# Moving the gate-over-sum product of eight attention units from VectorE to ScalarE

## The chip, the cores and the metric

The kernel runs on the 8 NeuronCores of one Trainium2 chip. The metric is the device time of the slowest core in microseconds (us), the median of repeated executions. Every core runs the same program on its own 64 of the 512 tokens; the cores don't talk to each other.

## The reference

The reference is one layer with two branches. The part that matters here is the attention branch: 8 heads of 64, ALiBi bias, and three attentions per head (compressed, selected, window) whose results are weighted by sigmoid gates. With 512 tokens the selected blocks are all visible blocks, so that selected and window attention are both causal attention over all keys, each with its own keys, values and gate:

```
s = jnp.einsum('bqhgd,bkhd->bhgqk', qb, kb).astype(jnp.float32) * ATTN_SCALE - slopes[:, :, None, None] * dist
p = masked_softmax(s, mask)
...
o = g[:, :, 0] * o_cmp + g[:, :, 1] * o_slc + g[:, :, 2] * o_win
```

The kernel multiplies each row of exponentials by one number, the gate divided by the sum of the row, before it is multiplied with the values. That number is the factor of this change. The other branch is a gated linear recurrence (LRU) over 512 channels; both branches are normalised, gated, projected by `w_out` and added to the input.

## The kernel before

Each core sees all 512 tokens, its own 64 in the last places. After the modulated norm and the projections (up to about 100 us) comes the attention stage. It works in 8 **units** u (line 70): the pair of heads a = u // 2 (2 heads by 64 own tokens fill the 128 partitions) and the branch b = u % 2 (selected or window). A unit passes through these steps:

- `scores(u)` (TensorE, lines 1171 to 1181): three matmuls of 128x512 into a bank of PSUM; from u = 2 on it waits for `biased` of unit u - 2, as there are two such banks.
- `add_bias(u)` (VectorE, line 883): adds the bias into `sc_sb[u % 3]` and takes the negated maximum of the row; it waits for the scores and, from u = 3 on, until unit u - 3 has been transposed.
- `prob(u)` (ScalarE, line 503): the exponential in place, and the sum of the row in `den`. The semaphore `probs` comes with the small instruction that reads the sum.
- `factor(u)` (VectorE, lines 889 and 890): `fac` = 1 / `den`, then `sc_sb` = `sc_sb` * `fac` * gate. This is what the change touches. It releases `p_scaled`.
- `turn(u)` (TensorE, line 1191): waits for `p_scaled`, transposes the four 128x128 pieces.
- `pt_copy(u)` (ScalarE, line 509): copies them from PSUM to `pt[u % 2]`.
- `values(u)` (TensorE, line 1200): waits for that copy, 16 matmuls into one output bank.

Each engine runs its instructions strictly in the order in which its program is written by hand; a wait holds up everything behind it on that engine. Between the steps of the units stand pieces of other work:

- on VectorE (lines 893 to 928): `gate_acc` (line 748, 128x1024), `compressed_keys` (a chain of small instructions, lines 839 to 842 and 576 to 581), `lru_factor` (797), `compressed_low` (847), `lru_input` (827, 830), `lru_scan` (835), `compressed_probs` (872 to 876), `compressed_values` (851) and `z_gain` (857, 859). Its last units read: `add_bias(7)`, `compressed_probs()`, `compressed_values()`, `gate_acc(3, (1,))`, `factor(7)`, `z_gain(1)`.
- on ScalarE (lines 515 to 560): `decay(3)` (475 to 478), `z_copy` (513), and, after `pt_copy(1)`, two table loads (525 and 528) with the square root of the LRU (527) between them, then `kc_st` (530), for which `compressed_low` on VectorE waits. Late in the order stand `prob(7)` (542), `y_sq` (544), `pt_copy(6)` (545) and the tanh of both z (548).
- on TensorE (lines 1226 to 1285): `z_project` (line 1000), the compressed branch, and late `turn(6)`, `z_turn` (1128), `values(6)`, `token_squares` (1223, waits for `y_sq`), `turn(7)`, `compressed_turn` (1168), the gate row (1267), `values(7)`, the compressed values (1274), `out_project(0)` and `out_project(CT)` (1216).

SyncE's queue of loads (lines 293 to 316) waits for `gate_used` and the like where it needs a slot again; the last weight pieces of `w_p` come in this way.

Of the kernel before, what the change touches and what calls it, by code (L numbers as in the profile page):

```python
# [4 lines left out]
ALU = mybir.AluOpType  # L5
ACT = mybir.ActivationFunctionType
# [66 lines left out]
def build_program(nc):  # L73
# [19 lines left out]
    def sb(name, shape, at, dt=F32):  # L93
        return nc.alloc_sbuf_tensor_at(name, shape, dt, offset=at)

    def small(name, shape, dt=F32):
        n = 1
        for d in shape[1:]:
            n *= d
        return sb(name, shape, region(4 * n), dt)  # L100
# [25 lines left out]
    sc_sb = [sb(f"sc_sb{n}", [P, S], r_a + 8192 + 2048 * n) for n in range(3)]  # L126
# [33 lines left out]
    gates = small("gates", [P, NBR, PAIRS])  # L160
    den, negmax, fac = small("den", [P, UNITS]), small("negmax", [P, UNITS]), small("fac", [P, UNITS])
# [10 lines left out]
    def bank(b):  # L172
        return ps[:, b, :]
# [12 lines left out]
    def sem(name):  # L186
        return nc.alloc_semaphore(name)
# [29 lines left out]
        "kv_mm", "kv_sq", "k_sum", "v_ready", "kn_ready", "kt_mm", "k_hi", "k_ready", "g24_mm",  # L217
        "g24_tanh", "gates_ready", "q_mm", "q_sq", "qn_ready", "qt_mm", "q_hi", "q_ready")]

    (bias_iota, bias_masked, bias_ready, scores_done, biased, probs, p_scaled, pt_done, pt_ready, pv_done, z_out, zt_mm, z_tanh, z_ready, o_mm,  # L220
     o_sq, o_ss, yn_ready, gate_used, gate_scaled, gate_clear, gate_mm, gate_bc, outl_mm, out_mm, lru_out, base_ready, res_ready, dchain, pchain) = [
        sem(n) for n in (
            "bias_iota", "bias_masked", "bias_ready", "scores_done", "biased", "probs", "p_scaled", "pt_done", "pt_ready", "pv_done", "z_out",
            "zt_mm", "z_tanh", "z_ready", "o_mm", "o_sq", "o_ss", "yn_ready", "gate_used", "gate_scaled", "gate_clear", "gate_mm",
            "gate_bc", "outl_mm", "out_mm", "lru_out", "base_ready", "res_ready", "dchain", "pchain")]

# [136 lines left out]
    def act_program(act):  # L363
        sc = nc.scalar
# [64 lines left out]
        def hidden_copy():  # L429

            act.wait_ge(ht_mm, 1)
            sc.activation(gl_g[:], bank(B_HT)[:, 0:HID].rearrange("p (m n) -> p m n", m=2), ACT.Copy).then_inc(gt_ready, 1)
# [39 lines left out]
        def decay(ct):  # L472

            act.wait_ge(ix_ready, ct + 1)
            sc.activation(lru_d[:, ct, :], lru_c[:, ct, :], ACT.Exp, scale=n4sp[:, ct:ct + 1], bias=n4sp[:, ct:ct + 1]).then_inc(a_ready, 1)
            sc.activation(lru_x[:, ct, 0:S], lru_c[:, ct, :], ACT.Tanh, scale=p4sp[:, ct:ct + 1], bias=p4sp[:, ct:ct + 1]).then_inc(a_ready, 1)
            act.wait_ge(a_ready, 3 * ct + 2)
            sc.activation(lru_c[:, ct, :], lru_d[:, ct, :], ACT.Square).then_inc(a_ready, 1)
# [21 lines left out]
        def prob(u):  # L500

            act.wait_ge(biased, u + 1)
            sc.activation(sc_sb[u % 3][:], sc_sb[u % 3][:], ACT.Exp, scale=-1.0, bias=negmax[:, u:u + 1], accum_out=den[:, u:u + 1]).then_inc(probs, 1)  # L503

        def pt_copy(u):
            act.wait_ge(pt_done, u + 1)
            if u >= 2:
                act.wait_ge(pv_done, u - 1)
            sc.activation(pt[u % 2][:], bank(B_PT[u % 2]).rearrange("p (k n) -> p k n", k=T), ACT.Copy).then_inc(pt_ready, 1)  # L509

        def z_copy(n):
            piece_wait(act, (PZN, PZL)[n] + 1)
            sc.activation(z_raw[n][:], bank(B_Z)[:, n * 256:n * 256 + 256], ACT.Copy).then_inc(z_out, 1)

        prob(0)
        hidden_copy()
        prob(1)
        act.wait_ge(kc_mm, 1)
        sc.activation(kc_m[:], bank(B_CK)[:, 256:256 + CW], ACT.Square, scale=0.5).then_inc(kc_sq, 1)
        decay(3)  # L520
        pt_copy(0)
        z_copy(0)
        prob(2)
        pt_copy(1)
        sc.activation(root[:, 2:3], eps[:], ACT.Sqrt).then_inc(rs_root, 1)
        act.wait_ge(one_less_a2, 2)
        sc.activation(lru_c[:], lru_c[:], ACT.Sqrt, scale=0.25).then_inc(sqrt_ready, 1)
# [2 lines left out]
        sc.activation(kc_st[:, 0, :], kc_f[:], ACT.Copy).then_inc(kc_hi, 1)  # L530
        prob(3)
        pt_copy(2)
        prob(4)
        pt_copy(3)
        prob(5)
        z_copy(1)
        pt_copy(4)
        prob(6)
        act.wait_ge(cs_sub, 1)
        sc.activation(c_s[:], c_s[:], ACT.Exp).then_inc(cs_exp, 1)  # L540
        pt_copy(5)
        prob(7)
        act.wait_ge(lru_h_ready, CT)
        sc.activation(y_sq[:], lru_h[:, :, S0:S], ACT.Square).then_inc(l_sq, 1)
        pt_copy(6)
        act.wait_ge(zt_mm, 2)
        for n in (1, 0):
            sc.activation(z_t[n][:], bank(B_Z)[:, n * 256:n * 256 + 256].rearrange("p (c n) -> p c n", c=CT), ACT.Tanh,
                          scale=0.5).then_inc(z_tanh, 1)
# [14 lines left out]
    def dve_program(dve):  # L564
        v = nc.vector
        n_link = [0]

        def link(ins):

            n_link[0] += 1  # L570
            ins.then_inc(dchain, 1)
            dve.wait_ge(dchain, n_link[0])
# [313 lines left out]
        def factor(u):  # L886

            dve.wait_ge(probs, u + 1)
            link(v.reciprocal(fac[:, u:u + 1], den[:, u:u + 1]))
            v.tensor_scalar(sc_sb[u % 3][:], sc_sb[u % 3][:], fac[:, u:u + 1], gates[:, 1 + u % 2, u // 2:u // 2 + 1], ALU.mult,  # L890
                            ALU.mult).then_inc(p_scaled, 1)

        gelu_mult()
        add_bias(0)
        add_bias(1)
        factor(0)
        factor(1)
        gate_acc(1, (1,))
        compressed_keys()
        add_bias(2)  # L900
        lru_factor(1)
        factor(2)
        gate_acc(2, (0,))
        add_bias(3)
# [382 lines left out]
    with nc.Block() as block:  # L1287
        block.sync(sync_program)
        block.gpsimd(pool_program)
        block.scalar(act_program)  # L1290
        block.vector(dve_program)
        block.tensor(pe_program)
# [80 lines left out]
```

## Time and profile before

| | us |
|---|---|
| median of 3 runs (lowest, highest) | 154.79 (154.75, 156.19) |
| the profiled execution: its own time | 155.56 |
| the profiled execution: span of the slowest core (core 4) | 153.8 |
| spans of the eight cores | 151.5 to 153.8 |
| core 4 busy: TensorE, VectorE, ScalarE | 135.7 (88%), 119.3 (78%), 74.2 (48%) |
| chain that ended last: TensorE, VectorE, ScalarE | 45%, 34%, 9% |

The span runs from the first to the last instruction of a core; the time of an execution holds some more around it, here 155.56 - 153.8 = 1.76 us. Times of rows count from the start of the core's own span. In a row of a timeline the first number is the start, the second the duration; what stands in brackets at its end is how long the engine sat idle ahead of it, and what released it. The granted clock (PEclk) is 1.00 at 2.4 GHz and 0.50 at 1.2 GHz.

### The profile page before, as it was taken

Reading aid. Unit: us, or ns where it says so; the run is one execution under the profiler, and the core shown is the slowest. Engines: PE = TensorE matmul, PEld = TensorE weight load, DVE = VectorE, ACT = ScalarE, POOL = GpSimd, SP = SyncE. Lnnn points to the kernel's source line nnn. Section 1 sums busy time; section 2 is a strip of 40 time slices with the busy share of each in tenths; the row PEclk is TensorE's granted clock in tenths of the full one; section 3 lists DMA queues with packets and bytes.
Section 4 is the critical chain, followed back from the end, with each engine's and each line's share of the span. In section 5 each row is a group of like instructions: output and inputs, shape, how many; then the busy total and the mean of one; then the engine's idle time right before and its main releaser. Section 6 shows DMA issues by size and latency. Waiting matters only on the chain.

```text
span 153.8 us, 2428 instructions; the slowest of 8 cores (151.5 to 153.8 us)
## 1 busy us (share of the span) xinstructions
PE 135.7 (88%) x918; PEld 99.9 (65%) x918; DVE 119.3 (78%) x260; ACT 74.2 (48%) x125; POOL 6.5 (4%) x19
## 2 busy tenths in 40 slices
PE   2649859999989989999999999999794989999970
PEld 1149847888767766999577766966553756885410
DVE  1288889999999998999973499978957999961231
ACT  3393242323331269830156999898494344435200
POOL 4000000000000014500000000000000000000000
PEclk9999999999999999999999999999999955558999
DMA  4999999999999969999999000298999994100002
GB/s 94 226 296 316 321 336 333 321 327 352 328 310 353 339 224 277 277 272 368 292 332 377 38 4 0 102 273 264 303 345 322 341 347 181 54 4 0 0 0 70
DMA packets 6223, 35.83 MB, mean 233 GB/s; under 512 B 706, under 2 KB 962, under 8 KB 2884
## 3 DMA queue, kind: packets, MB, share of 16 engines
q1 hardware_dynamic: 6130, 35.55, 72.3%
q8 instruction: 7, 0.11, 0.3%
q10 hardware_dynamic: 82, 0.14, 0.2%
q14 instruction: 4, 0.03, 0.1%
HBM read 35.42 MB, written 0.26 MB: 232 GB/s over the span
## 4 chain that ended last, share of the span: by engine, by line
PE 45%; DVE 34%; ACT 9%; issue 5%; DMA 4%; DVEq 0%
DVE raw L659 12%; PE ps L1012 5%; PE ps L1022 5%; PE ps L1216 5%; PE ps L1083 5%; PE ps L1013 4%; DVE a_lo L676 4%; DMA xc<-x_t 4%; DVE h_hl L681 3%; PE ps L976 3%; PE ps L1191 3%; PE ps L1180 3%; PE ps L1060 3%; PE ps L1000 2%; PE ps L1200 2%
## 5 line engine op out<-in xcount | busy, mean ns | idle before, releaser
L976 PE MATMUL ps<-h_hl,a_hi 128*128 128x512 f32 x96 | 25.8, 411 | 3.1 <-ACT h_hl L405 3.1
L976 PEld LDWEIGHTS ps<-h_hl,a_hi 128*128 128x128 f32 x96 | 18.7, 199 | 8.8 <-issue 4.9
L659 DVE CUSTOM_DVE_ANT_0 raw<-raw,c_b,xc 128x1024 f32<-128x1024 f32 x16 | 19.9, 1278 | 0.0
L405 ACT ACTIVATE h_hl<-xc,mod 128x512 fp32r<-128x512 f32 x8 | 5.8, 723 | 24.2 <-DVE xc L669 24.2
L1012 PE MATMUL ps<-hi,h_hl 128*128 128x256 f32 x64 | 16.0, 289 | 0.0
L1013 PE MATMUL ps<-hi,h_hl 128*128 128x256 f32 x64 | 15.6, 282 | 0.0
L1012 PEld LDWEIGHTS ps<-hi,h_hl 128*128 128x128 f32 x64 | 12.2, 191 | 2.0 <-issue 2.0
L976 PE MATMUL ps<-h_hl,a_lo 128*128 128x512 f32 x48 | 13.4, 419 | 0.0
L1013 PEld LDWEIGHTS ps<-hi,h_hl 128*128 128x128 f32 x64 | 12.2, 191 | 0.0
L503 ACT ACTIVATE sc_sb<-sc_sb,negmax 128x512 f32<-128x512 f32 x8 | 5.7, 718 | 12.2 <-DVE negmax L883 12.2
L1000 PE MATMUL ps<-raw,h_own 128*64 128x256 f32 x96 | 11.6, 384 | 0.0
L976 PEld LDWEIGHTS ps<-h_hl,a_lo 128*128 128x128 f32 x48 | 9.9, 206 | 2.2
L1200 PEld LDWEIGHTS ps<-pt,v_sb 128*64 128x64 f32 x128 | 6.0, 179 | 6.9 <-ACT pt L509 5.1
L963 PEld LDWEIGHTS ps<-ones,sq_sum 128*128 128x128 f32 x32 | 7.0, 330 | 5.2 <-DVE sq_sum L598 5.2
L748 DVE SCALAR_TENSOR_TENSOR gacc<-raw,c_silu,gacc 128x1024 f32<-128x1024 f32 x8 | 10.2, 1275 | 0.1
L963 PE MATMUL ps<-ones,sq_sum 128*128 128x1 f32 x32 | 7.1, 353 | 3.5 <-DVE sq_sum L598 3.5
L1200 PE MATMUL ps<-pt,v_sb 128*64 128x64 f32 x128 | 7.2, 274 | 2.9 <-ACT pt L509 2.9
L1022 PEld LDWEIGHTS ps<-raw_lo,h_hl 128*128 128x128 f32 x64 | 8.2, 192 | 1.6 <-issue 1.6
L1022 PE MATMUL ps<-raw_lo,h_hl 128*128 128x256 f32 x64 | 9.0, 286 | 0.0
L1180 PE MATMUL ps<-k_st,q_st 64*128 64x512 f32 x24 | 8.8, 485 | 0.1
L1000 PEld LDWEIGHTS ps<-raw,h_own 128*64 128x64 f32 x96 | 6.4, 137 | 3.3 <-issue 0.7
L716 DVE SCALAR_TENSOR_TENSOR lru_h<-lru_x,xc,lru_h 128x512 f32<-128x512 f32 x12 | 8.1, 747 | 0.1
(201 smaller groups left out, 242.9 us busy)
## 6 DMA issues: line engine op xcount, KB each, us to landing
raw<-w_p SPq DMA_DIRECT2D x12, 1024.0 KB, 14.4
raw<-ada SPq DMA_DIRECT2D x8, 1024.0 KB, 14.3
w<-w SPq DMA_DIRECT2D x2, 2048.0 KB, 15.6
raw<-gate_w SPq DMA_DIRECT2D x4, 1024.0 KB, 14.3
a_raw<-w_a SPq DMA_DIRECT2D x8, 384.0 KB, 14.9
xc<-x_t SPq DMA_DIRECT2D x3, 512.0 KB, 9.2
xc<-x_t SPq DMA_DIRECT2D x1, 568.0 KB, 5.7
bd<-w_rg SPq DMA_DIRECT2D x1, 256.0 KB, 11.2
```

Of the source, the lines that this page charges most:

```text
L659: v.tensor_tensor_reduce(out=r[:, part], in0=r[:, part], in1=c_b[:], scale=0.5, scalar=b_col[:, part, k:k + 1], op0=ALU.mult, op1=ALU.add, ...
L716: v.scalar_tensor_tensor(out=lru_h[:, ct, :], in0=lru_x[:, ct, i:i + S], scalar=cols_a[:, ct, R_CW + i:R_CW + i + 1], in1=lru_h[:, ct, :], ...
L748: ins = v.scalar_tensor_tensor(out=gacc[:], in0=r[:, j, :], scalar=c_silu[:, k:k + 1], in1=gacc[:], op0=ALU.mult, op1=ALU.add)
L963: last = mm(bank(B_SS)[:, 64 + t:65 + t], sq_sum[:, n, t * P:(t + 1) * P], ones[:, 0:1], start=(n == 0 and t == 0), stop=(n == 3 and t == ...
L976: last = mm(dst, w[k % A_HL][:, m * P:(m + 1) * P], a[:, k, :], start=(k == 0 and n == 0), stop=(k == KC - 1 and n == 2))
L1000: last = mm(ps[e * OWN:e * OWN + OWN, dst[0], dst[1]:dst[1] + 256], h_own[:, k, :], w_own(p0 + half)[:, kk, e * 256:e * 256 + 256], start= ...
L1012: mm(dst, h_lo[:, k, tok], w_hi(p)[:, kk, cols], start=(k == 0 and t % 2 == 0), stop=False)
L1013: mm(dst, h_hi[:, k, tok], w_hi(p)[:, kk, cols], start=False, stop=False)
L1022: last = mm(dst, h_hi[:, k, t * P:(t + 1) * P], w_lo(p)[:, kk, s * 256:(s + 1) * 256], start=False, stop=(k == KC - 1 and t % 2 == 1))
L1083: last = mm(ps[w * HD:w * HD + 2 * NCMP, B_HID, 0:HID], cmp_x[w][:, var, j8, KV * var:KV * (var + NCMP)], w1[w][:, j, :], start=(j == 0), ...
L1180: last = mm(bank(B_S[u % 2]), q_st[rows, qp, a % 2, :], k_st[rows, b, kp, :], start=(n == 0), stop=(n == 2))
L1200: last = mm(ps[e * HD:e * HD + HD, B_O, a * OWN:(a + 1) * OWN], v_sb[:, b, a // 2, kt, :], pt[u % 2][:, kt, e * HD:e * HD + HD], start=(u ...
```

## The change

VectorE no longer multiplies the 128x512 probabilities. `factor(u)` keeps the reciprocal and multiplies it by the gate, on 128x1, and releases a new semaphore `fac_ready`. ScalarE gets eight new instructions `p_scale(u)`: an Identity activation in place on `sc_sb[u % 3]` whose scale is the column of `fac`. They release `p_scaled`, for which `turn(u)` waits as before. Their places in ScalarE's order are written by hand.

```diff
+        def p_scale(u):
+
+            act.wait_ge(fac_ready, u + 1)
+            sc.activation(sc_sb[u % 3][:], sc_sb[u % 3][:], ACT.Identity, scale=fac[:, u:u + 1]).then_inc(p_scaled, 1)
+
...
         prob(0)
         hidden_copy()
         prob(1)
+        p_scale(0)
         act.wait_ge(kc_mm, 1)
         sc.activation(kc_m[:], bank(B_CK)[:, 256:256 + CW], ACT.Square, scale=0.5).then_inc(kc_sq, 1)
+        p_scale(1)
         decay(3)
         pt_copy(0)
         z_copy(0)
         prob(2)
         pt_copy(1)
+        p_scale(2)
         sc.activation(root[:, 2:3], eps[:], ACT.Sqrt).then_inc(rs_root, 1)
...
         prob(3)
         pt_copy(2)
+        p_scale(3)
         prob(4)
         pt_copy(3)
+        p_scale(4)
         prob(5)
         z_copy(1)
         pt_copy(4)
+        p_scale(5)
         prob(6)
         act.wait_ge(cs_sub, 1)
         sc.activation(c_s[:], c_s[:], ACT.Exp).then_inc(cs_exp, 1)
         pt_copy(5)
+        p_scale(6)
         prob(7)
+        p_scale(7)
         act.wait_ge(lru_h_ready, CT)
         sc.activation(y_sq[:], lru_h[:, :, S0:S], ACT.Square).then_inc(l_sq, 1)
         pt_copy(6)
...
             dve.wait_ge(probs, u + 1)
             link(v.reciprocal(fac[:, u:u + 1], den[:, u:u + 1]))
-            v.tensor_scalar(sc_sb[u % 3][:], sc_sb[u % 3][:], fac[:, u:u + 1], gates[:, 1 + u % 2, u // 2:u // 2 + 1], ALU.mult,
-                            ALU.mult).then_inc(p_scaled, 1)
+            v.tensor_tensor(fac[:, u:u + 1], fac[:, u:u + 1], gates[:, 1 + u % 2, u // 2:u // 2 + 1], ALU.mult).then_inc(fac_ready, 1)
```

## Rows read from the trace of the kernel before

**Rows 1.** The page, core 4: TensorE's clock and the DMA share in 40 slices, tenths
```profile
PEclk9999999999999999999999999999999955558999
DMA  4999999999999969999999000298999994100002
```

**Rows 2.** Span and mean granted clock of core 1, from the list of cores
```profile
core 1: 152.5 us, clock 0.989
```

**Rows 3.** VectorE's timeline on core 1, units 1 and 2 and the restart
```profile
105.55 0.55 DVE L890 TENSOR_SCALAR sc_sb<-sc_sb,fac,gates 128x512 f32<-128x512 f32 x1
106.01 1.28 DVE L748 SCALAR_TENSOR_TENSOR gacc<-raw,c_silu,gacc 128x1024 f32<-128x1024 f32 x1
...
112.02 0.15 DVE L889 RECIPROCAL fac<-den 128x1 f32<-128x1 f32 x1
...
117.28 0.19 DVE L847 TENSOR_TENSOR kc_st<-kc_f,kc_st 128x32 fp32r<-128x32 f32 x1 [2.60 <-ACT kc_st L530]
117.39 0.20 DVE L827 TENSOR_TENSOR lru_d<-lru_d,edge 128x28 f32<-128x28 f32 x1
```

**Rows 4.** ScalarE's groups by form: busy us, mean ns of one
```profile
L405 ACT ACTIVATE h_hl<-xc,mod 128x512 fp32r<-128x512 f32 x8 | 5.8, 723 | 24.2 <-DVE xc L669 24.2
L468 ACT ACTIVATE bias<-bias 128x512 f32<-128x512 f32 x3 | 1.7, 637 | 0.0
L415 ACT ACTIVATE lru_h<-lru_x,xc 128x512 f32<-128x512 f32 x4 | 2.9, 805 | 0.7 <-DVE lru_x L705 0.7
```

**Rows 5.** ScalarE's timeline on core 1, around the first table load
```profile
111.00 0.72 ACT L503 ACTIVATE sc_sb<-sc_sb,negmax 128x512 f32<-128x512 f32 x1 [1.98 <-DVE negmax L883]
111.63 0.19 ACT L503 ACTIVATION_READ_ACCUMULATOR sc_sb<-sc_sb,negmax 128x1 f32 x1
...
112.32 1.28 ACT L525 ACT_TABLE_LOAD   x1
```

**Rows 6.** VectorE's timeline on core 1, units 5 to 7
```profile
125.59 0.69 DVE L883 CUSTOM_DVE_ANT_0 sc_sb<-ps,bias 128x512 f32<-128x512 f32 x1 [0.26 <-PE ps L1180]
...
135.73 0.14 DVE L889 RECIPROCAL fac<-den 128x1 f32<-128x1 f32 x1
```

**Rows 7.** ScalarE's timeline on core 1, behind the last exponential
```profile
133.98 0.40 ACT L544 ACTIVATE y_sq<-lru_h 128x256 f32<-128x256 f32 x1
134.28 0.58 ACT L509 ACTIVATE pt<-ps 128x512 f32<-128x512 f32 x1
```

**Rows 8.** TensorE's timeline on core 1: a wait and its follower, then the last units
```profile
113.56 1.95 PE L1000 MATMUL ps<-raw,h_own 128*64 128x256 f32 x16
...
118.49 1.12 PE L1200 MATMUL ps<-pt,v_sb 128*64 128x64 f32 x16 [2.10 <-ACT pt L509]
119.40 3.11 PE L1000 MATMUL ps<-raw,h_own 128*64 128x256 f32 x16
...
134.91 0.69 PE L1200 MATMUL ps<-pt,v_sb 128*64 128x64 f32 x16 [1.15 <-ACT pt L509]
...
136.51 0.66 PE L1191 MATMUL ps<-ident,sc_sb 128*128 128x128 f32 x4 [0.50 <-DVE sc_sb L890]
```

**Rows 9.** Core 4's timelines of VectorE and TensorE, last units
```profile
134.15 0.14 DVE L889 RECIPROCAL fac<-den 128x1 f32<-128x1 f32 x1
...
134.41 1.12 PE L1200 MATMUL ps<-pt,v_sb 128*64 128x64 f32 x16
...
136.22 1.12 PE L1191 MATMUL ps<-ident,sc_sb 128*128 128x128 f32 x4
```

**Rows 10.** Core 0's timeline of TensorE at 2.4 GHz, values(6) to turn(7)
```profile
135.27 0.69 PE L1200 MATMUL ps<-pt,v_sb 128*64 128x64 f32 x16 [0.25 <-ACT pt L509]
...
136.30 0.66 PE L1191 MATMUL ps<-ident,sc_sb 128*128 128x128 f32 x4
```

**Rows 11.** Stretches of 2 us, core 1 then core 3; the clock stands behind POOL's busy time
```profile
118.00:120.00 2.00, 1.51 (x20) 1.32 (x22) 2.00 (x3) 0.44 (x1) 0.00 (x0) 0.61 0.99 340
...
128.00:130.00 2.00, 1.41 (x19) 1.09 (x19) 1.93 (x4) 0.74 (x3) 0.00 (x0) 0.57 0.30 37
```

More of the change, by code:

```diff
@@ L218, in build_program @@
         "g24_tanh", "gates_ready", "q_mm", "q_sq", "qn_ready", "qt_mm", "q_hi", "q_ready")]
-    (bias_iota, bias_masked, bias_ready, scores_done, biased, probs, p_scaled, pt_done, pt_ready, pv_done, z_out, zt_mm, z_tanh, z_ready, o_mm,
+    (bias_iota, bias_masked, bias_ready, scores_done, biased, probs, fac_ready, p_scaled, pt_done, pt_ready, pv_done, z_out, zt_mm, z_tanh, z_ready, o_mm,
      o_sq, o_ss, yn_ready, gate_used, gate_scaled, gate_clear, gate_mm, gate_bc, outl_mm, out_mm, lru_out, base_ready, res_ready, dchain, pchain) = [
         sem(n) for n in (
-            "bias_iota", "bias_masked", "bias_ready", "scores_done", "biased", "probs", "p_scaled", "pt_done", "pt_ready", "pv_done", "z_out",
+            "bias_iota", "bias_masked", "bias_ready", "scores_done", "biased", "probs", "fac_ready", "p_scaled", "pt_done", "pt_ready", "pv_done", "z_out",
             "zt_mm", "z_tanh", "z_ready", "o_mm", "o_sq", "o_ss", "yn_ready", "gate_used", "gate_scaled", "gate_clear", "gate_mm",
```

## The prediction

> **What bounds the kernel now.** I read the page first: on core 4, the slowest (span 153.8 us), TensorE is busy 88%, VectorE 78%, ScalarE 48%, and TensorE's clock is at half rate in four slices of the attention stage [rows 1]. An average doesn't say who is late at which place, so next came the list of cores: core 1 is hardly slowed by the clock and yet needs 152.5 us [rows 2]. A core at full clock is thus bound by something else, and both kinds have to be worked out. Last I read the chain that ended last and the timelines of the three engines from 100 us on. On core 1 the stage reads:
>
> - From 105 to 112 us VectorE has no idle time; ScalarE waits for it (1.98 us ahead of the third exponential) [rows 5].
> - From 112.32 us the chain is ScalarE's: table load, square root, table load, `kc_st`. VectorE waits 2.60 us for the last of these and starts again at 117.28 us [rows 3].
> - From there to factor(7) at 135.73 us VectorE is nearly without a gap; the one pause (0.26 us) is for TensorE's scores of unit 5, ahead of the row at 125.59 us [rows 6].
> - turn(7) starts at 136.51 us [rows 8], and from there to the end of the last matmuls TensorE has no gap. Whatever delays turn(7) delays the end by as much.
>
> On core 4, at half clock, TensorE is the bound already from about 124 us: values(6) starts at 134.41 us without a wait [rows 9].
>
> **The change part by part.** First the prices.
>
> *VectorE, per unit.* Removed is the 128x512 product: from its start to that of the next instruction are 106.01 - 105.55 = 0.46 us [rows 3]. Added is a product on 128x1. The trace has none directly followed by other work except on 128x32, which starts 0.11 us ahead of its follower and takes 0.19 us [rows 3]. I take 0.11 us; the bounds are 0 and the 0.19 us of its whole duration. Saving: 0.46 - 0.11 = 0.35 us per unit (0.27 to 0.46). The wait between reciprocal and product stays.
>
> *ScalarE, per unit.* An Identity in place, SBUF to SBUF, 128x512, with one column operand. Nearest row: 0.723 us (Identity with a column as bias); below it stands 0.637 us (a scaled Copy without a column), above it 0.805 us (two columns) [rows 4]. I take 0.72 us from start to result, and 0.63 us to the start of the next instruction, as the exponential of the same shape shows (111.63 - 111.00) [rows 5]. Of Exp, Tanh, Square, Copy and Identity none needs a load between it and the next in this trace, and all eight new instructions stand where the Exp table is active, so I add no table load.
>
> *A rule against it.* The product takes 0.55 us on VectorE [rows 3] and will take about 0.72 us on ScalarE [rows 4]. The Trainium skill ("ScalarE: Activation LUTs", section "Rules for kernel authors") says to use VectorE, not ScalarE, for a multiplication. By that rule alone each unit gets later by the difference; in this kernel VectorE is also the fuller engine, so that the trace leaves room for the opposite, and place in the order decides.
>
> Now the places, on core 1.
>
> *(a) Units 0 to 2 and the table loads.* p_scale(0) stands in a hole of ScalarE ahead of `kc_m`. p_scale(1) pushes decay(3) by 0.63 us, but that is needed only at lru_factor(1), more than a microsecond later: nothing. gate_acc and the chain of small instructions behind factor(1) come 0.35 us earlier, and so do prob(2) (110.65) and pt_copy(1) (ends about 111.9). But the table load now stands behind p_scale(2), and this needs factor(2): the reciprocal at 112.02 - 0.35 = 111.67 us [rows 3], the product 0.19 us later, its result after 0.17 more, a hop of 0.03: p_scale(2) from 112.06 to 112.78, table load at 112.80 instead of 112.32 [rows 5]. **+0.48 us** for everything up to VectorE's restart (117.76 instead of 117.28 us). So three units' saving of 1.05 us on VectorE buys 0.35, and the new instruction takes more than that back.
>
> *(b) From the restart to factor(7).* Factors 3 to 6 save 4 x 0.35 = 1.40 us where VectorE is the bound. That would put factor(7) 0.92 us earlier. But `values(2)` and z_project behind it on TensorE start 0.48 us later too (prob(3) and pt_copy(2) follow the table loads), and the scores of unit 5 come out of that queue: add_bias(5), which already waits for them, comes at 125.59 + 0.48 = 126.07 us [rows 6]. The savings of factors 3 and 4 are lost in this wait; those of 5 and 6 remain: 0.48 - 0.70 = -0.22 us. Factor(7) starts at 135.51 us. Units 3 to 6 have room on ScalarE (it waited 1.7 to 4 us ahead of each exponential), and a latency that is 0.4 us longer from factor to turn is hidden behind the next unit.
>
> *(c) The tail.* This is the large term. In ScalarE's new order p_scale(7) stands **ahead** of `y_sq` and pt_copy(6), and it has to wait for factor(7), which on VectorE stands behind compressed_probs, compressed_values and a gate_acc. Before, `y_sq` ran at 133.98 and pt_copy(6) at 134.28 us, well ahead of factor(7) [rows 7]. Now: factor(7) 135.51; fac_ready 0.35 later and a hop of 0.03, p_scale(7) at 135.89; `y_sq` at 136.52 (+0.63); pt_copy(6) at 136.82 (+0.30, the spacing in [rows 7]) to 137.40; values(6) at 137.44 instead of 134.91 us [rows 8]. TensorE's queue behind values(6): token squares, turn(7), all the rest. values(6) to turn(7) takes 136.30 - 135.27 = 1.03 us when nothing else is late [rows 10], so turn(7) starts at 138.47 us instead of 136.51. **+1.96 us**, and TensorE has no gap after that: the whole is the end's delay. The copy of unit 6 had been done in the shadow of factor(7); that shadow is gone. `z_gain` and `yl_ready` also move back by some 2 us, but were 2.5 us ahead of their reader.
>
> *(d) A core at half clock (core 4).* TensorE is the bound from 124 us, a half-rate unit takes as long as VectorE's 3.7 us, so that savings on VectorE end in waits for scores; factor(7) stays at 134.15 us [rows 9]. p_scale(7) at 134.53, `y_sq` 135.16, pt_copy(6) 135.46 to 136.06 (0.60 on this core), values(6) at 136.10 instead of 134.41 us [rows 9]: **+1.69 us**.
>
> *Loads.* gate_acc moves by -0.35 to +0.5 us, and the loads of weights have died down by the 35th slice, some 131 to 135 us [rows 1], at least 5 us ahead of out_project: nothing.
>
> Sum: core 4 gives 153.8 + 1.69 = 155.5 us of span, and 155.56 + 1.69 = 157.25 us for this execution. Core 1 gives 152.5 + 1.96 = 154.5. The profiled execution lies 0.77 us above the median of the runs; from the median the sum is 154.79 + 1.7 to 2.0 = 156.5 to 156.8 us. The new idle time of TensorE ahead of values(6) can only cost clock, not give it (next part), for which I add 0.3 us. **Forecast: 157.0 us, slower by 1.4%**, its own range 156.3 to 157.9.
>
> **Rivals.**
>
> *Half clock in the tail (slower still).* On core 1 TensorE waited 2.10 us until 118.49, and values(2) and z_project behind it took 1.12 and 3.11 us, where such groups took 0.69 and 1.95 us at full clock [rows 8]: 1.6 us lost; the granted clock of 118 to 120 us was 0.61 [rows 11]. The new wait ahead of values(6): the old one began at 134.91 - 1.15 = 133.76 us [rows 8]; turn(6) moves it to about 134.2, and 137.44 - 134.2 = 3.2 us. If the clock falls there in the same way, it costs as much again: 157.0 + 1.6 = 158.6 us. For it: the wait is longer than the old one. Against: before that old wait TensorE had had others, and core 3, with the same wait, kept its clock until about 128.3 us (0.57 over 128 to 130) [rows 11]. The Trainium skill ("TensorE: Matmul & The Clock Gate", Part 1) says that an idle array drops to half rate and activity releases it; the trace agrees, with 0.61 behind the 2.10 us wait.
>
> *VectorE's relief reaches the end (about the same).* If the scores don't hold add_bias(5) back (TensorE at full clock from 117 us on), all of 1.40 us arrives: factor(7) -0.92 us, turn(7) +1.26 us, 154.79 + 1.26 = 156.05; and on a core like 4, where turn(7) started 136.22 - 134.15 = 2.07 us after factor(7) [rows 9], about nothing is lost. 155.3 to 156.3 us, say 155.9. For it: core 3 had such a run. Against: six of the eight cores show a low clock at 118 to 121 us.
>
> *VectorE was the only bound (faster).* All seven savings ahead of factor(7), 2.45 us, arrive there, which needs p_scale(2) to cost the table loads nothing. Then turn(7) is at 136.51 + 2.18 - 2.45, -0.3 us; and with a low clock avoided on the slowest core by the earlier work, up to -1.3 us (the 153.8 of core 4 against the 152.5 of core 1) more: 153.7 us. The 2.18 is the way through p_scale(7) at an unmoved factor(7) (1.96 + 0.22); from a saving above this the change wins. Against: VectorE idles 2.60 us at `kc_st` [rows 3], where savings of units 0 to 2 end.
>
> *It doesn't do what it says:* the compiler puts an Identity behind a table load of 1.28 us. Eight times, or once in the chain: +1.3 us or more on the forecast. Nothing in the trace supports it.
>
> **How the numbers follow.** A difference of 1% is what a measurement of this kernel can tell from none. Forecast 0.52; half clock in the tail (with the table load) 0.23; relief reaches the end 0.19; faster 0.06. Slower by over 1% means above 156.34 us: the first two and a little of the third, 0.75. Within 1%: most of the third, a piece of the forecast's lower edge and of the fourth, 0.21. Faster: 0.04. The range goes from 155.7 (into the third) to 159.2 us (the second, with the upper price of the ScalarE instruction).
>
> **What would show it.** Right: the table load of line 525 follows a p_scale and starts 0.4 to 0.6 us later against prob(2)'s start plus pt_copy(1); the copy of unit 6 starts after p_scale(7), with values(6) idle 2 us or more on "pt"; turn(7) 2.9 to 3.1 us after factor(7) at full clock (0.78 before); VectorE's `fac` product about 0.17 us; p_scale 0.70 to 0.74 us. Wrong: values(6) without a wait; a VectorE that idles nowhere in 118 to 135 us and ends 2 us earlier; table loads beside Identity; a clock at 1.00 from 116 us on all cores.

## The result, and the profile after

| | before | after |
|---|---|---|
| median, us (lowest, highest) | 155.49 (154.75, 167.01), 4 runs | 159.64 (159.03, 160.36), 4 runs |
| ratio after to before | | 1.0285, 95% interval 1.0200 to 1.0371 |
| profiled execution, us | 155.56 | 160.36 |
| spans of the eight cores, us | 151.5 to 153.8 | 155.0 to 158.6 |

Some executions of a program on all eight cores are some per cent longer, with the cores of one die at a lower clock; such runs, that of 167.01 us among them, are left out of every ratio here. The change makes the kernel slower by 2.9%, some 4.4 us. The forecast was 157.0 us (+2.2), its range ended at 159.2: the direction and the place were right, the size was missed by half, and the measured time lies outside the range.

The list of cores after the change. No core keeps its clock as core 1 did before (0.989, [rows 2]):

```profile
core 0: 158.6 us, clock 0.925
core 1: 155.8 us, clock 0.934
core 2: 156.1 us, clock 0.945
```

VectorE on core 1, timeline. Beside [rows 3]: the product on 128x1 gives the engine back after 0.08 us; the restart behind `kc_st` now waits 3.79 us instead of 2.60; and behind factor(5) VectorE waits 0.74 us for the scores of unit 6. Before, the same add_bias(6) had no wait (its row stands below the others):

```profile
103.32 0.16 DVE L902 RECIPROCAL fac<-den 128x1 f32<-128x1 f32 x1 [0.62 <-ACT sc_sb L503]
103.52 0.16 DVE L903 TENSOR_TENSOR fac<-fac,gates 128x1 f32<-128x1 f32 x1
103.60 1.28 DVE L761 SCALAR_TENSOR_TENSOR gacc<-raw,c_silu,gacc 128x1024 f32<-128x1024 f32 x1
...
115.69 0.19 DVE L860 TENSOR_TENSOR kc_st<-kc_f,kc_st 128x32 fp32r<-128x32 f32 x1 [3.79 <-ACT kc_st L538]
...
126.76 0.69 DVE L896 CUSTOM_DVE_ANT_0 sc_sb<-ps,bias 128x512 f32<-128x512 f32 x1 [0.74 <-PE ps L1192]
...
133.87 0.14 DVE L902 RECIPROCAL fac<-den 128x1 f32<-128x1 f32 x1
```

```profile
128.83 0.69 DVE L883 CUSTOM_DVE_ANT_0 sc_sb<-ps,bias 128x512 f32<-128x512 f32 x1
```

ScalarE on core 1. First p_scale(2) and the table load behind it, then what [rows 7] showed. The last p_scale waits 2.27 us for `fac`, and `y_sq` and the copy of unit 6 (`pt`, line 514) stand behind it:

```profile
109.99 0.72 ACT L508 ACTIVATE sc_sb<-sc_sb,fac 128x512 f32<-128x512 f32 x1
110.73 1.28 ACT L533 ACT_TABLE_LOAD   x1
...
134.25 0.72 ACT L508 ACTIVATE sc_sb<-sc_sb,fac 128x512 f32<-128x512 f32 x1 [2.27 <-DVE fac L903]
134.87 0.40 ACT L557 ACTIVATE y_sq<-lru_h 128x256 f32<-128x256 f32 x1
135.18 0.58 ACT L514 ACTIVATE pt<-ps 128x512 f32<-128x512 f32 x1
```

TensorE on core 1, beside [rows 8]: values(6) waits for that copy, and every group from it to the gate row runs at half rate: the last transposes take 1.11 us instead of 0.66, the gate row (line 1279) 1.98 us instead of 1.08. Then come two rows of the same core before the change, the gate row and the first output projection, and last the granted clock after the change in stretches of 2 us (behind GpSimd's busy time):

```profile
133.27 1.06 PE L1140 MATMUL ps<-ident,z_raw 128*128 128x128 f32 x4
135.81 1.12 PE L1212 MATMUL ps<-pt,v_sb 128*64 128x64 f32 x16 [1.47 <-ACT pt L514]
...
137.61 1.11 PE L1203 MATMUL ps<-ident,sc_sb 128*128 128x128 f32 x4
138.65 1.92 PE L1180 MATMUL ps<-ident,c_s 128*32 128x128 f32 x8
140.50 1.98 PE L1279 MATMUL ps<-gacc,ones 128*64 128x512 f32 x4
```

```profile
138.09 1.08 PE L1267 MATMUL ps<-gacc,ones 128*64 128x512 f32 x4
...
140.15 3.65 PE L1216 MATMUL ps<-raw,y 128*64 128x512 f32 x16
```

```profile
134.00:136.00 2.00, 0.53 (x6) 0.19 (x6) 0.18 (x2) 1.75 (x5) 0.00 (x0) 0.50 0.00 0
...
140.00:142.00 2.00, 2.00 (x7) 0.65 (x7) 0.00 (x0) 0.59 (x1) 0.00 (x0) 0.50 0.00 0
142.00:144.00 2.00, 2.00 (x30) 1.21 (x28) 0.39 (x1) 1.46 (x2) 0.00 (x0) 0.90 0.00 0
```

Spans of cores also differ by when their first input lands. So the stage is best read from factor(1) on, in pieces of each core's timelines. turn(7) stands for the start of the last transposes. Means over the eight cores of one profiled execution, in us:

| from, to | before | after | difference |
|---|---|---|---|
| factor(1) to VectorE's restart | 11.93 | 12.38 | +0.45 |
| factor(1) to factor(7) | 30.51 | 31.09 | +0.58 |
| factor(7) to turn(7) | 1.25 | 3.45 | +2.19 |
| turn(7) to the first output projection | 4.06 | 5.63 | +1.57 |
| that projection to the end | 12.36 | 12.35 | 0 |
| factor(1) to the end | 48.19 | 52.51 | +4.32 |

The differences of the second to fourth rows add up to the whole 4.3 us (the first is part of the second). From turn(7) to the projection every core now took 5.16 to 6.23 us, which means half clock in a part of it; before, six cores took 3.63 or 3.64 us and two (cores 3 and 4) 5.46 and 5.24. values(6) starts 1.93 or 1.94 us after factor(7) on every core; before it was -0.82 to +0.39.

### The profile page after: what moved, and what is told of

Its sections match the earlier page's. It is cut to its first block, busy times and chain, and to the rows that moved or that the text cites. A ratio compares the mean times of both kernels' runs of the same rounds, so it can differ in the third digit from the quotient of the medians.

```text
span 158.6 us, 2436 instructions; the slowest of 8 cores (155.0 to 158.6 us)
## 1 busy us (share of the span) xinstructions
PE 138.1 (87%) x918; PEld 100.8 (64%) x918; DVE 116.7 (74%) x260; ACT 79.5 (50%) x133; POOL 6.9 (4%) x19
## 4 chain that ended last, share of the span: by engine, by line
PE 48%; DVE 29%; ACT 7%; DMA 7%; issue 5%; SPq 1%; DVEq 0%; ACTq 0%
DVE raw L672 11%; DMA xc<-x_t 7%; PE ps L1024 5%; PE ps L1034 4%; PE ps L1228 4%; PE ps L1095 4%; PE ps L1025 4%; DVE a_lo L689 4%; PE ps L1012 4%; PE ps L1212 4%; PE ps L1192 3%; DVE h_hl L694 3%; PE ps L988 3%; PE ps L1072 3%; PE ps L1203 2%
## 5 line engine op out<-in xcount | busy, mean ns | idle before, releaser
L988 PE MATMUL ps<-h_hl,a_lo 128*128 128x512 f32 x48 | 12.9, 407 | 0.0
L1012 PE MATMUL ps<-raw,h_own 128*64 128x256 f32 x96 | 12.8, 414 | 0.0
L1212 PEld LDWEIGHTS ps<-pt,v_sb 128*64 128x64 f32 x128 | 6.9, 201 | 9.2 <-ACT pt L514 6.2
L1212 PE MATMUL ps<-pt,v_sb 128*64 128x64 f32 x128 | 8.0, 296 | 4.5 <-ACT pt L514 4.5
L1012 PEld LDWEIGHTS ps<-raw,h_own 128*64 128x64 f32 x96 | 7.0, 150 | 4.0 <-issue 1.8
L508 ACT ACTIVATE sc_sb<-sc_sb,fac 128x512 f32<-128x512 f32 x8 | 5.8, 720 | 6.1 <-DVE fac L903 6.0
```

The costliest lines, as they stand in the source:

```text
L988: last = mm(dst, w[k % A_HL][:, m * P:(m + 1) * P], a[:, k, :], start=(k == 0 and n == 0), stop=(k == KC - 1 and n == 2))
L1012: last = mm(ps[e * OWN:e * OWN + OWN, dst[0], dst[1]:dst[1] + 256], h_own[:, k, :], w_own(p0 + half)[:, kk, e * 256:e * 256 + 256], start= ...
L1212: last = mm(ps[e * HD:e * HD + HD, B_O, a * OWN:(a + 1) * OWN], v_sb[:, b, a // 2, kt, :], pt[u % 2][:, kt, e * HD:e * HD + HD], start=(u ...
```

## The experiments

Three other chips ran them, on which the kernel before has medians of 158.6 to 161.0 us. The ratio goes by the slowest core, whose clock differs from run to run (in the runs of the kernel before that e0 is compared with, the cores' mean clocks lie between 0.86 and 0.92); so I give beside it the difference in the mean of the eight spans over the compared runs, whose standard error is 0.16 to 0.35 us. The eight of this table ran on one chip; e2 and e3 rest on three compared runs each. The last two columns are means over the cores of one profiled execution.

| | on ScalarE; other edit | ratio (95%) | mean span, us | factor(7) to turn(7) | to projection |
|---|---|---|---|---|---|
| e0 | all, the changed kernel | 1.0273 (1.0175, 1.0371) | +4.74 | 3.64 | 5.52 |
| e1 | all; p_scale(7) late | 1.0073 (1.0006, 1.0139) | +1.23 | 1.79 | 4.03 |
| e2 | unit 7 | 1.0146 (1.0066, 1.0225) | +3.99 | 3.36 | 5.66 |
| e3 | units 3 to 6 | 0.9869 (0.9796, 0.9942) | -0.72 | 1.08 | 3.63 |
| e4 | unit 2 | 1.0025 (0.9956, 1.0093) | +1.11 | 1.20 | 4.03 |
| e5 | all; wait of values(6) filled | 1.0110 (1.0037, 1.0183) | +2.41 | 2.98 | 4.22 |
| e6 | unit 7; p_scale(7) late | 1.0012 (0.9957, 1.0067) | +0.12 | 1.44 | 3.84 |
| e7 | units 3 to 6; factor(7) early | 0.9953 (0.9896, 1.0010) | -0.53 | 2.39 | 3.63 |

**The theory** was "place": what costs the time is that p_scale(7) stands ahead of the copy of unit 6. The first rival was "latency": a product on ScalarE is dearer, wherever it stands. Four kernels tell them apart. The changed kernel came along once more:

> The changed kernel once more, for comparison on the same chip: 3.5 to 5 us above the kernel before in the mean of the eight spans; turn(7) 3.0 to 3.7 us after factor(7); 5.2 to 6.2 us from turn(7) to the first output projection.

It repeats the result there (+4.74 us).

*e1: only the place of p_scale(7) is changed.*

```diff
         prob(7)
-        p_scale(7)
...
                           scale=0.5).then_inc(z_tanh, 1)
+        p_scale(7)
         pt_copy(7)
```

> All eight products stay on ScalarE; only p_scale(7) moves, from ahead of y_sq and the copy of unit 6 to behind that copy and the tanh of both z. Theory 'place': values(6) no longer waits for p_scale(7); turn(7) starts 1.2 to 2.1 us after factor(7) instead of 3.0 to 3.7; TensorE's work from turn(7) to the first output projection takes 3.6 us again on most cores instead of 5.2 to 6.2; the time is 0.3 to 1.2 us above the kernel before instead of 4.3. Rival 'latency' (the product is simply dearer on ScalarE and each unit's way to the transpose longer): the time stays 2.5 us or more above the kernel before, as all eight products are still there.

Measured +1.23 us in the mean of the spans, ratio 1.0073: all eight products are still on ScalarE and three quarters of the loss are gone; the upper end of what was expected was 1.2. Core 4's timelines of ScalarE and TensorE show the order restored, the copy of unit 6 ahead of the last product, and turn(7) waiting for that product alone:

```profile
137.76 0.57 ACT L514 ACTIVATE pt<-ps 128x512 f32<-128x512 f32 x1
138.24 0.64 ACT L560 ACTIVATE z_t<-ps 128x256 f32<-128x256 f32 x2
139.58 0.72 ACT L508 ACTIVATE sc_sb<-sc_sb,fac 128x512 f32<-128x512 f32 x1 [0.70 <-DVE fac L903]
```

```profile
138.39 0.69 PE L1212 MATMUL ps<-pt,v_sb 128*64 128x64 f32 x16 [0.48 <-ACT pt L514]
...
140.35 0.66 PE L1203 MATMUL ps<-ident,sc_sb 128*128 128x128 f32 x4 [0.87 <-ACT sc_sb L508]
```

*e2: one product of eight, in the early place; e6: the same product in the late place.* In these two and in e3, e4, e7 and e10 to e12, `factor(u)` keeps the old product for the units that aren't named:

```diff
+            if u in ON_ACT:
                 v.tensor_tensor(fac[:, u:u + 1], ...).then_inc(fac_ready, 1)
+            else:
+                v.tensor_scalar(sc_sb[u % 3][:], ...).then_inc(p_scaled, 1)
```

> Unit 7 alone is multiplied on ScalarE, in the place of the changed kernel; units 0 to 6 stay on VectorE. Theory 'place': nearly the whole loss is there: turn(7) 3.0 to 3.9 us after factor(7), and 1 to 2 us more in the tail at a lower clock; 3 to 4.3 us slower than the kernel before. Rival 'latency': an eighth of the loss, 0.5 us, at most 1 us.

> Unit 7 alone on ScalarE as before, but p_scale(7) behind the copy of unit 6 and the tanh of both z. Theory 'place': what is left is the product's own extra latency (0.36 us from factor(7) to turn(7)), on cores where turn(7) waits for it: mean of the spans +0.1 to +0.5 us, against +4.0 with the same instruction in the early place. Rival (the instruction itself or something it does to TensorE's clock costs the time): +2 us or more.

Measured +3.99 and +0.12 us: one and the same instruction costs 4 us ahead of the copy and next to nothing behind it. TensorE on core 4, values(6) and turn(7), e2 first and e6 below it (factor(7) was at 138.60 and 139.19 us):

```profile
140.54 1.12 PE L1210 MATMUL ps<-pt,v_sb 128*64 128x64 f32 x16 [2.54 <-ACT pt L515]
...
142.34 1.12 PE L1201 MATMUL ps<-ident,sc_sb 128*128 128x128 f32 x4
```

```profile
139.25 0.69 PE L1210 MATMUL ps<-pt,v_sb 128*64 128x64 f32 x16 [0.25 <-ACT pt L515]
...
140.41 0.66 PE L1201 MATMUL ps<-ident,sc_sb 128*128 128x128 f32 x4
```

"Latency" has fallen. In e2's ratio the effect is smaller, 0.7% to 2.3% or 1.1 to 3.6 us; the mean of the spans lies just above that.

*e3: units 3 to 6 alone; e4: unit 2 alone.*

> Units 3 to 6 on ScalarE, units 0 to 2 and 7 on VectorE. Theory 'place': neither the table loads nor the copy of unit 6 are held up; where VectorE is the bound, 0.35 us per unit are saved: factor(7) comes up to 1.4 us earlier after the restart on cores at full clock, 0 where TensorE is at half clock; the time is between 1.3 us less and 0.2 us more than the kernel before. Rival 'latency': 4/8 of 4.3 us, 2.1 us slower.

> Unit 2 alone on ScalarE, ahead of the table load. Here factors 0 and 1 save VectorE nothing, so that the table load moves by reciprocal, product, hop and p_scale: about +0.8 us, and VectorE's restart as much (12.75 us after factor(1) instead of 11.93). Theory: the end moves by 0.5 to 0.9 us, more if TensorE's longer wait ahead of values(2) lets its clock fall on more cores. Rival (this step costs nothing since VectorE isn't the bound behind it): within 0.3 us.

e3 is 1.3% faster than the kernel before (interval 0.6% to 2.0%), e4 0.25% slower by the ratio, which is not clear of none, and +1.11 us in the mean, a little above what was expected. In e4 VectorE's restart comes 12.76 us after factor(1) on core 4, against 11.93 in e6, where no product stands ahead of the table load: ScalarE's timeline shows the load behind the product as predicted:

```profile
114.42 0.57 ACT L515 ACTIVATE pt<-ps 128x512 f32<-128x512 f32 x1
115.11 0.72 ACT L509 ACTIVATE sc_sb<-sc_sb,fac 128x512 f32<-128x512 f32 x1
115.85 1.28 ACT L532 ACT_TABLE_LOAD   x1
```

The parts add up: 3.99 + 1.11 - 0.72 = +4.4 us against +4.7 of the whole. Units 0 and 1 alone were not tried. e1 does not fit as well: it should cost what e4, e3 and e6 cost together, 0.5 us, and costs 1.2; what the other 0.7 us are stays open (four values with errors of about 0.2 us each go into that difference).

What e3 gains does not come from VectorE alone. Beside e6, which keeps units 3 to 6 on VectorE, the time from factor(1) to factor(7) is shorter by 0.24 us (30.21 against 30.45), the piece from factor(7) to turn(7) by 0.36, and the last piece by 0.21.

*e5: is it the idle wait that keeps the clock low?* About half of the loss is the delay of turn(7) (+2.19 us in the table of stages); the rest had still to be explained. Six transposes whose result nobody reads fill part of the wait:

```diff
         z_turn(0)
+        pe.wait_ge(biased, 7)
+        for n in range(6):
+            turned(bank(B_S[0])[:, 0:P], h_own[:, 0:2, :].rearrange("p k n -> p (k n)"), ident[:])
         values(6)
```

> The changed kernel with six transposes whose result nobody reads in TensorE's wait ahead of values(6) (0.85 us of work at full clock, 1.6 at half). Theory 'idle' (the missing work in this wait is what holds the tail at half clock): the wait shrinks to under 0.6 us on throttled cores, the clock rises earlier, turn(7) to the first output projection takes 4.0 to 4.8 us in the mean of the cores instead of 5.6, and the span is 0.7 to 1.5 us shorter than the changed kernel's. Rival 'phase' (the low stretch lasts as long whatever TensorE does in the wait): no change, or up to 0.2 us longer.

More work made the kernel 2.3 us faster in the mean of the spans, +2.41 instead of +4.74 us, and more than the 0.7 to 1.5 us expected. TensorE on core 3, the changed kernel first, then the filled one. values(6) starts at the same distance from factor(7) in both (1.94 and 1.93 us), but the clock has risen: the groups from there on take 0.69, 0.66, 1.06, 1.08 us instead of 1.12, 1.12, 1.91, 1.98.

```profile
138.50 1.06 PE L1140 MATMUL ps<-ident,z_raw 128*128 128x128 f32 x4
141.04 1.12 PE L1212 MATMUL ps<-pt,v_sb 128*64 128x64 f32 x16 [1.48 <-ACT pt L514]
...
142.84 1.12 PE L1203 MATMUL ps<-ident,sc_sb 128*128 128x128 f32 x4
143.89 1.91 PE L1180 MATMUL ps<-ident,c_s 128*32 128x128 f32 x8
145.74 1.98 PE L1279 MATMUL ps<-gacc,ones 128*64 128x512 f32 x4
```

```profile
139.52 1.24 PE L1272 MATMUL ps<-ident,h_own 128*128 128x128 f32 x6
141.20 0.69 PE L1212 MATMUL ps<-pt,v_sb 128*64 128x64 f32 x16 [0.45 <-ACT pt L514]
...
142.23 0.66 PE L1203 MATMUL ps<-ident,sc_sb 128*128 128x128 f32 x4
142.82 1.06 PE L1180 MATMUL ps<-ident,c_s 128*32 128x128 f32 x8
143.81 1.08 PE L1282 MATMUL ps<-gacc,ones 128*64 128x512 f32 x4
```

The cores of this run divide: on the five where 0.19 to 0.46 us of the wait were left, turn(7) to the projection took 3.63 us, which is full clock; on the three that came at full clock, where the six transposes took 0.82 us and 2.57 or 2.58 us of waiting were left, it took 5.14 to 5.25. The rival "phase", in the form that TensorE's work in the wait changes nothing, has fallen. The Trainium skill ("TensorE: Matmul & The Clock Gate", Part 1) says that an idle array goes to half rate and that activity releases it. This pair of traces agrees: with the wait empty values(6) began at 0.50, with the wait filled at full clock.

The length of the wait alone does not settle what follows, though. In e2, core 2 had the same wait of 1.47 us; its clock was 0.61 over 138 to 140 us, came back during the wait, and stayed at 1.00 behind it, so that turn(7) to the projection took 3.63 us:

```profile
140.75 0.69 PE L1210 MATMUL ps<-pt,v_sb 128*64 128x64 f32 x16 [1.47 <-ACT pt L515]
...
143.35 1.08 PE L1277 MATMUL ps<-gacc,ones 128*64 128x512 f32 x4
```

*e7, e9 to e12: towards a better version.* Two further edits were tried: `factor(7)` ahead of the last `gate_acc`, and 14 unread transposes in the old wait ahead of values(2), on the kernel before (e9), with units 3 to 6 (e10), and with units 3 to 6 and the early factor(7) as well (e11, again as e12). e7 has the early factor(7) and units 3 to 6, without the transposes; its edit beside e3 is:

```diff
-        gate_acc(3, (1,))
         factor(7)
+        gate_acc(3, (1,))
```

> Units 3 to 6 on ScalarE, the rest on VectorE, and factor(7) ahead of the last gate_acc in VectorE's order. factor(7) comes 1.2 us earlier where VectorE is the bound; the mean of the spans falls by 0.7 (as without the swap) and by 0.3 to 1.2 us more; 1.0 to 1.9 us below the kernel before. If TensorE at half clock is the bound on most cores, the swap gives under 0.3 us.

The swap gave nothing (-0.53 us, against -0.72 without it and -1.0 to -1.9 expected): factor(7) came 1.2 us earlier (29.03 instead of 30.21 us behind factor(1)), and turn(7) 1.3 us later behind it, as TensorE then had its own queue to finish.

> The kernel before with 14 transposes whose result nobody reads in TensorE's wait ahead of values(2) (about 1.9 us of work at full clock in a wait of 2.1 us). Theory 'idle': fewer cores fall to half clock at 118 to 135 us, cores that do not need 47.0 to 47.2 us from factor(1) to the end instead of 48 to 49.7; the mean of the spans falls by 0.5 to 1.2 us. Rival: the low stretches don't depend on this wait; 0 to +0.2 us.

> Units 3 to 6 on ScalarE, and the same 14 transposes ahead of values(2). If the filling keeps the clock, VectorE is the bound behind the restart and its 1.4 us arrive on most cores: mean of the spans 1.5 to 2.2 us below the kernel before. If not: -0.7 us, as without the transposes.

> As the one with units 3 to 6 and the filling, and factor(7) ahead of the last gate_acc. At full clock turn(7) waits for factor(7), so that the swap gives up to 1 us more: 2.0 to 3.0 us below the kernel before; at half clock, nothing or a small loss (the swap gave +0.2 us without the filling).

> Units 3 to 6 on ScalarE, the transposes ahead of values(2) and factor(7) ahead of the last gate_acc, once more for an interval. From the two dies of the run before (1.0 and 1.3 us less in the mean of the spans): 0.985 to 0.995 of the kernel before. If it lies above 0.995, the filling and the swap have given nothing beyond what units 3 to 6 alone gave (0.987), and that stays the version to take.

As times these are inconclusive: too few comparable runs are left for an interval. Medians: e9 156.57, e10 156.45, e11 156.64 us against 158.60 of the kernel before on that chip; e12 157.07 against 158.78 on another. In the mean of cores 0 to 3, over all runs, e9 lies 0.2 us below the kernel before, e10 0.8, e11 1.0, with standard errors of 0.4 to 0.5; in that of cores 4 to 7 it is 0.7, 1.4 and 1.3 us, with 0.4 to 0.6. In e12 one run of 165.97 us leaves cores 0 to 3 open; cores 4 to 7 lie 1.35 us lower, with a standard error of 0.1. The gains of e9 to e11 are smaller than was expected, and that e10 and e11 beat e3 is not shown. The version that does beat the kernel before clear of noise, by 0.6% to 2.0%, is e3: units 3 to 6 on ScalarE, the others on VectorE; against the changed kernel it is 5.5 us shorter in the mean of the spans.

The traces tell two things that the times don't. In e9 the wait ahead of values(2) was down to 0.37 to 0.43 us and values(2) ran at full clock (0.69 us) on all eight cores, which it had done on four in the trace of the kernel before. Yet every core fell to half clock later: five between 121 and 130 us, three between 134 and 138 us. So filling this wait put the low stretch off and did not remove it. And in e10 two cores, 0 and 1, kept a clock of 1.00 from 112 to 148 us. Core 0's factor(1) and factor(7):

```profile
103.92 0.17 DVE L899 RECIPROCAL fac<-den 128x1 f32<-128x1 f32 x1 [0.23 <-ACT sc_sb L504]
...
132.68 0.14 DVE L899 RECIPROCAL fac<-den 128x1 f32<-128x1 f32 x1
```

That is 28.76 us (28.75 on core 1), against 30.02 to 30.04 on the eight cores of e9, where the products are on VectorE. At full clock 1.27 us of VectorE's saving arrive at factor(7); on the other six cores of e10, which fell to half clock, between nothing and 0.6.

## Why the prediction was wrong, point by point

- **Prices.** p_scale 0.72 us, 0.62 or 0.63 us to the next start (forecast 0.72 and 0.63). The product on 128x1 holds VectorE for 0.08 us, not 0.11. No table load came with Identity.
- **(a) Table loads, +0.48 us.** Measured +0.45; e4 confirms the mechanism. Right.
- **(b) Restart to factor(7), -0.22 to 0 us from factor(1).** Measured +0.58 in the mean. On every core the scores held add_bias(5), (6) or (7) back, on core 1 the last two. There I had let units 5 and 6 keep their savings, because its clock had been full before; now it stood at half from 122 us on, and why it fell at that place is open. Core 5, at 1.00 from 122 to 134 us, waited for the scores of unit 5 alone (0.88 us), as the sum had it, and its factor(7) came 0.47 us earlier. The missed term is thus the clock, and e10 shows the same: 1.27 us arrive at full clock, 0 to 0.6 where it falls.
- **(c) Tail, the copy of unit 6 behind p_scale(7).** values(6) 1.93 us after factor(7) in the sum, 1.93 or 1.94 on all cores; turn(7) 2.96 us after it, measured 2.96 or 2.97 on the three cores at full clock (core 2: 135.52 to 138.48). This step was right, and e1, e2 and e6 show it to be the cause. On the five at half clock turn(7) came 3.74 us after factor(7), for which (d) had 2.07 + 1.69 = 3.76.
- **The allowance of 0.3 us for the clock is the step that failed.** turn(7) to the projection took 1.57 us more in the mean, with half clock in a part of it on all eight cores instead of two. These 1.3 us above the allowance and the 0.6 to 0.8 us missed in (b), which are the clock too, are the missing 2 us. I had priced the low stretch right, as a rival (1.6 us, for a time of 158.6 us), but gave it a chance of 0.23 and left it out of the sum, because core 3 had kept its clock behind the same wait ahead of values(2). In fact seven of the eight cores stood at 0.50 at 130 to 132 us, before the new wait. On cores 0, 1, 4 and 6 the clock stayed there through it: core 0 stood at 0.50 from 126 to 144 us, where before it had risen at about 134.3. On cores 2, 3 and 7 it rose ahead of values(6) and fell again behind it, and core 5 fell from 1.00 in a wait of 3.23 us. e5 shows that the idleness of this wait does it on cores that arrive at half clock.
- **The other rivals.** Relief that reaches the end, and VectorE as the only bound: both asked that savings pass a TensorE which then was at half clock. Neither happened. The mechanism of the first is real, as cores 0 and 1 of e10 show, but it needs a clock that stays up.
- **The range** ended at the rival of the low stretch with the dearer product (159.2 us). It had room for the delayed copy and a low stretch behind it, and none for a factor(7) that comes 0.58 us later instead of 0.2 us earlier.

## What to carry to other kernels

Moving work to the emptier engine is worth what its place in that engine's order allows: ask for each moved instruction what stands behind its wait. Here, in the mean of the spans, one of eight cost 4 us, four of them gained 0.7, and the engine's busy share (48%) told nothing of it. And price a new wait of TensorE twice: once as a delay, and once for the work around it at half clock. Filling such a wait with unread work made one kernel faster (e5), and in another (e9) only put the low stretch off, so it has to be tried.

## What the runs showed of the hardware

- Six unread transposes, 1.24 us of work at half clock, took 2.3 us off the mean of the spans (e5 against e0).
- A wait of 1.47 us went with a low clock for long behind it: on core 0 after the change TensorE was busy without a gap from 140 to 144 us at 0.50, and rose only at about 145.5 us, 7 us after values(6) had begun. The same wait on core 2 of e2 was followed by 1.00.
- A busy TensorE can stay at half clock: on core 4 before the change it was busy all the time from 126 to 138 us, at 0.50 throughout.
- On the chips of the experiments the granted clock stood at about 0.8 over long stretches of dense work ahead of the attention stage; the chip of the result didn't show this. On the chip of e0 to e7 the mean granted clock of a core was 0.86 to 0.92 with the kernel before (0.94 to 0.99 on the chip of the result) and 0.85 to 0.90 with the changed one (e0), so that it met both. The row of e3's page of the profile, in which it begins with slice 9:

```profile
PEclk9999999988888888888899999888899595579999
```
